# Retention outputs of a hybrid diffusion layer: the norm's small statistics move to GpSimd, and one of two decayed queries moves to VectorE

## The chip, the cores and the metric

The kernel runs on all 8 cores of one Trainium2 chip as one program; cores do not talk to each other. Each core takes one batch element and one half of its 4096 latent tokens (the second half is handed over reversed, so that both halves run the same program). The metric is the device time of the slowest core in microseconds (us). Lower is better. In this text PE is TensorE, DVE is VectorE, ACT is ScalarE, POOL is GpSimd and SP is SyncE.

## What is computed

The layer is an adaLN-modulated norm, an input projection whose columns feed two head groups (four gated DeltaNet heads and four retention heads), an output projection with a gated residual, and a SwiGLU block. The change touches only the outputs of the retention heads. Cut to that part, the reference is:

```python
def head_group_norm(t, g):
    mu = jnp.mean(t, axis=-1, keepdims=True)
    var = jnp.mean(jnp.square(t - mu), axis=-1, keepdims=True)
    return (t - mu) * lax.rsqrt(var + NORM_EPS) * g

def step(R, xs):                       # retention, one chunk, one direction
    q_c, k_c, v_c = xs
    o = jnp.einsum('bhik,bhkv->bhiv', q_c * xi[..., None], R)
    R = g_chunk * R + jnp.einsum('bhjk,bhjv->bhkv', k_c * zeta[..., None], v_c)
    return R, o

r_f = retention_chunkwise(rq, rk, rv, lg[0])
r_b = to_bwd(retention_chunkwise(to_bwd(rq), to_bwd(rk), to_bwd(rv), lg[1]))
o_ret = head_group_norm(r_f + r_b, ret_norm_g) * jax.nn.silu(rg)
```

So the queries are needed in two decayed copies, one per direction (`q_c * xi`), and each output row of 128 numbers is normalized with its own mean and variance.

## The kernel before

The kernel works in stages: adaLN and the first norm, the four DeltaNet heads (to about 900 us), the retention heads, and from about 1188 us the output projection and the SwiGLU block. The retention heads are done two at a time, in two passes `p = 0, 1`. A pass first builds the states (`*_sums`) and then the outputs (`*_outs`). The outputs are the place of the change.

Every engine runs a program of its own, written by hand in a fixed order, and engines meet only at semaphores (`wait_ge`, `then_inc`). An `*_outs` function is a loop of rounds `i = 0 .. NO + 2` with `NO = 8`. In a round the engines work on different blocks (256 tokens by 2 heads) in a software pipeline: round `i` projects and rotates the queries of block `i`, makes scores and outputs' inputs for block `i - 1`, and outputs, norm and gate for block `i - 2`. One block passes these steps, with the names that rows of the trace show:

- PE projects queries into a PSUM bank; DVE multiplies them with the rotary tables (`rts<-bank,cs_sb`, four instructions); POOL adds the halves (`qtok<-rts`, two instructions). PE turns keys and queries around into PSUM bank 4; ACT copies both to SBUF (`kqT<-bank`).
- POOL makes the two decayed queries from `kqT` and the decay table `arow` (rows `q<-kqT,arow`, signal `r_q01`). PE makes scores; DVE multiplies them with the decay mask (`qkm<-bank,Dsum`). POOL decays keys (`kd<-kown,kds`), DVE carries the backward state on (`S1f`).
- PE sums the output rows (`pe_rows`: from `qkm`, and from the two decayed queries with the two states; rows `bank<-vown,qkm`, `bank<-S0b,q`, `bank<-S1b,q`). ACT copies them (`of<-bank`) and squares them (`vring<-bank`).
- DVE reduces both to sums per row (`rst<-of`, `rst<-vring`). Three DVE instructions on 128x4 numbers (`rst<-rst`) make mean, squared mean and variance. ACT turns that into 1/sqrt by a logarithm and an exponential (`rst<-rst`, two instructions, behind a table load). DVE normalizes (`of<-of,rst`, four instructions), POOL multiplies with the gate (shown as `vring<-of,rzs`; it writes `ry`), PE turns the result (`bank<-idb,vring`), ACT writes it to `yT`.

In its round DVE has the order rotary, state, reductions, `qkm`, variance, normalize. POOL has the order decayed queries, `qtok`, `kd`, gate; in rounds 2, 4 and 6 of pass 1 it also issues two weight transfers each for the later SwiGLU block (`hT<-w_fi`), and in round 7 of pass 0 two for `rwq`. ACT has the order output copies (`of`, square), `kqT`, SiLU of the gate, state copy, `yT`, logarithm and exponential. The last rounds of pass 0 also hold PE's key and value projections of pass 1 (`bank<-rwk,hT`), and the last rounds of pass 1 hold the output projection. In rounds 0 to 3 of pass 1 DVE has an instruction that scales output weights (`rwk<-hT,csmf,g`).

Most instructions go through helper functions, so a row's line is that of a helper (L122 is `tensor_tensor`, L107 `matmul`), and the tile names tell the instructions apart.

Of the kernel before, what the change touches and what calls it, by code (L numbers as in the profile page):

```python
# [10 lines left out]
ALU = mybir.AluOpType  # L11

CTX, LAT, DM, HD, C = 256, 4096, 1024, 128, 128
# [192 lines left out]
def build():  # L206
# [20 lines left out]
    def sig(name):  # L227
        return Signal(top.enter_context(nc.semaphore(name)))
# [4 lines left out]
    with top:  # L233
        banks = [top.enter_context(nc.psum_tensor("bank%d" % i, [128, 512], F32)) for i in range(8)]

        def bank16(i):
            return banks[i][:, :].bitcast(BF16)
# [96 lines left out]
        arow = SB(esE, "arow", [128, 2, 4, 128], F32)  # L334
# [6 lines left out]
        q01 = [SB(esE, "q01%d" % i, [128, 2, 4, 128], BF16) for i in range(2)]  # L341
# [49 lines left out]
        r_k = sig("r_k"); r_v = sig("r_v"); r_rot = sig("r_rot"); r_kt = sig("r_kt"); r_kd = sig("r_kd"); r_vt = sig("r_vt"); r_kv = sig("r_kv")  # L391
        r_S0 = sig("r_S0"); r_S0b = sig("r_S0b"); r_S1 = sig("r_S1"); r_S1b = sig("r_S1b")
        r_q = sig("r_q"); r_z = sig("r_z"); r_qrot = sig("r_qrot"); r_qt = sig("r_qt"); r_zs = sig("r_zs"); r_tr = sig("r_tr"); r_kq = sig("r_kq")
        r_kd1 = sig("r_kd1"); r_kv1 = sig("r_kv1"); r_q01 = sig("r_q01"); r_qk = sig("r_qk"); r_qkm = sig("r_qkm"); r_o = sig("r_o")
        r_of = sig("r_of"); r_sum = sig("r_sum"); r_var = sig("r_var"); r_rs = sig("r_rs"); r_xn = sig("r_xn"); r_y = sig("r_y"); r_yp = sig("r_yp"); r_yT = sig("r_yT")
        d_row = sig("d_row"); d_wo = (d_xt + d_adw)[0:8]; d_ob = [sig("d_ob%d" % i) for i in range(2)]; wo_dve = yp.later();
        d_x1 = [sig("d_x1%d" % i) for i in range(8)]; x1p = xp.later(); x1_ok = inv.later(); f_rstd = dec.later(); f_xn = m_ok.later()
# [91 lines left out]
        NO = len(outs)  # L489
# [715 lines left out]
        def pe_rows(pe, p, n):  # L1205
            c0 = outs[n] - OWN0
            pe.wait_ge(*r_q01.at(p, n))
            pe.wait_ge(*r_S0b.at(p, OWN1 - 1))
            if n == 0:
                pe.wait_ge(*r_S1.at(p, "far"))  # L1210
            else:
                pe.wait_ge(*r_of.at(p, n - 1))
            if n >= 2:
                pe.wait_ge(*r_yT.at(p, n - 2))
            pe.wait_ge(*r_S1b.at(p, outs[n]))
            pe.wait_ge(*r_qkm.at(p, n))
            for jj in range(2):
                for h in range(2):
                    o = banks[7][:, (2 * jj + h) * 128:(2 * jj + h + 1) * 128]
                    pe.matmul(o, qkm[:, 2 * jj + h, :], vown[:, c0 + jj, h, :], True, False)  # L1220
                    pe.matmul(o, q01[n % 2][:, 0, 2 * jj + h, :], S0b[:, c0 + jj, h, :], False, False)
                    m = pe.matmul(o, q01[n % 2][:, 1, 2 * jj + h, :], S1b[n % 2][:, jj, h, :], False, True)
            m.then_inc(*r_o.up((p, n)))
# [13 lines left out]
        def pe_turns(pe, p, n):  # L1237
            c0 = outs[n] - OWN0
            if n >= 1:
                pe.wait_ge(*r_kq.at(p, n - 1))  # L1240
            else:
                pe.wait_ge(*r_S0.at(p, OWN1 - 1))
            pe.wait_ge(*r_qt.at(p, n))
            for g in range(4):
                pe.transpose(bank16(4)[:, g * 128:(g + 1) * 128], kown[:, c0 + g // 2, g % 2, :], idb[:])
            for g in range(4):
                m = pe.transpose(bank16(4)[:, (4 + g) * 128:(5 + g) * 128], qtok[:, g // 2, g % 2, :], idb[:])
            m.then_inc(*r_tr.up((p, n)))
# [1022 lines left out]
        def dve_outs(dve, p):  # L2271
            for i in range(NO + 3):
                if i < NO:
                    if i == 0:
                        dve.wait_ge(*r_kt.at(p, NS - 1))
                    dve.wait_ge(*r_q.at(p, i))
                    dve_rope(dve, i % 2, banks[i % 2], outs[i]).then_inc(*r_qrot.up((p, i)))
                elif p == 0 and i < NO + 2:
                    dve_sumrope(dve, 1, i - NO)
                n = i - 1  # L2280
                if 0 <= n < NO:
                    dve.wait_ge(*r_kv1.at(p, n))
                    c0 = outs[n]
                    for c in (c0 + 1, c0):
                        if c - 1 < OWN0:
                            continue
                        if c == OWN1 - 1:
                            dve.wait_ge(*r_S1.at(p, "far"))
                        else:
                            dve.wait_ge(*r_S1.at(p, c))  # L2290
                            dve.wait_ge(*r_S1b.at(p, c + 1))
                        for h in range(2):
                            m = dve.scalar_tensor_tensor(S1f[(c - 1) % 2][:, h, :], S1f[c % 2][:, h, :], gC[:, 4 + 2 * p + h:5 + 2 * p + h],
                                                         banks[5][:, (2 * (c - c0) + h) * 128:(2 * (c - c0) + h + 1) * 128], ALU.mult, ALU.add)
                        m.then_inc(*r_S1.up((p, c - 1)))
                n = i - 2
                if 0 <= n < NO:
                    st = rst[n % 2]
                    dve.wait_ge(*r_of.at(p, n))
                    dve.tensor_reduce(st[:, 0, :], of[n % 2])  # L2300
                    dve.tensor_reduce(st[:, 1, :], osq).then_inc(*r_sum.up((p, n)))
                n = i - 1
                if 0 <= n < NO:
                    dve.wait_ge(*r_qk.at(p, n))
                    if p == 0 and n == 0:
                        dve.wait_ge(*rc_dve.at("Dsum"))
                    dve.tensor_tensor(qkm[:].rearrange("p (j h) x -> p j h x", j=2), banks[6][:, :].rearrange("p (j h x) -> p j h x", j=2, h=2),
                                      Dsum[:, 2 * p:2 * p + 2, :].unsqueeze(1).to_broadcast([128, 2, 2, 128]), ALU.mult).then_inc(*r_qkm.up((p, n)))
                n = i - 2
                if 0 <= n < NO:  # L2310
                    dve.wait_ge(*r_sum.at(p, n))
                    dve.tensor_scalar(st[:, 0, :], st[:, 0, :], 1.0 / HD, None, ALU.mult).then_inc(*r_var.up(("mean", p, n)))
                    dve.wait_ge(*r_var.at("mean", p, n))
                    dve.tensor_tensor(st[:, 2, :], st[:, 0, :], st[:, 0, :], ALU.mult).then_inc(*r_var.up(("m2", p, n)))
                    dve.wait_ge(*r_var.at("m2", p, n))
                    dve.scalar_tensor_tensor(st[:, 1, :], st[:, 1, :], 1.0 / HD, st[:, 2, :], ALU.mult, ALU.subtract).then_inc(*r_var.up((p, n)))
                n = i - 2
                if 0 <= n < NO:
                    st = rst[n % 2]
                    dve.wait_ge(*r_rs.at(p, n))  # L2320
                    for g in range(4):
                        m = dve.tensor_scalar(of[n % 2][:, g, :], of[n % 2][:, g, :], st[:, 0, g:g + 1], st[:, 3, g:g + 1], ALU.subtract, ALU.mult)
                    m.then_inc(*r_xn.up((p, n)))
                if p and 0 <= i < 4:
                    if i == 0:
                        dve.wait_ge(*r_v.at(1, NS - 1))
                    dve_wo(dve, 4 + i)
                if p and i >= NO:
                    if i > NO + 1:
                        dve_h2T(dve, i - NO - 2)  # L2330
                    if i > NO:
                        dve_xn(dve, i - NO - 1)
                    dve_x1(dve, i - NO)
# [247 lines left out]
        def pool_decayed(pool, p, i):  # L2581
# [4 lines left out]
            c0 = outs[i] - OWN0  # L2586
            pool.tensor_tensor(kd[i % 2][:], kown[:, c0:c0 + 2, :, :], kds[:, 1, p, :, :].unsqueeze(3).to_broadcast([128, 2, 2, 128]), ALU.mult).then_inc(*r_kd1.up((p, i)))

        def pool_outs(pool, p):
            pool_decayed(pool, p, 0)  # L2590
            for i in range(NO + 3):
                n = i - 1
                if 0 <= n < NO:
                    pool.wait_ge(*r_kq.at(p, n))
                    pool.wait_ge(*rc_dve.at("arow"))
                    for d in range(2):
                        m = pool.tensor_tensor(q01[n % 2][:, d, :, :].rearrange("p (j h) x -> p j h x", j=2), kqT[n % 2][:, 1, :, :].rearrange("p (j h) x -> p j h x", j=2),
                                               arow[:, d, 2 * p:2 * p + 2, :].unsqueeze(1).to_broadcast([128, 2, 2, 128]), ALU.mult)
                    m.then_inc(*r_q01.up((p, n)))
                if i < NO:  # L2600
                    pool.wait_ge(*r_qrot.at(p, i))
                    r = rts[i % 2]
                    pool.tensor_tensor(qtok[:, :, :, 0:64], r[:, 0], r[:, 1], ALU.subtract)
                    pool.tensor_tensor(qtok[:, :, :, 64:128], r[:, 2], r[:, 3], ALU.add).then_inc(*r_qt.up((p, i)))
                if i + 1 < NO:
                    pool_decayed(pool, p, i + 1)
                n = i - 2
# [172 lines left out]
```

## Time and profile before

| What | Value |
|---|---|
| time, 3 runs | median 1717.57 us (1715.1 to 1850.06) |
| the profiled execution | 1714.57 us |
| its span, slowest core (core 0) | 1713.0 us; the other cores 1703.3 to 1711.0 us |
| PE busy | 1550.3 us (91%) |
| DVE busy | 1006.4 us (59%) |
| ACT busy | 782.1 us (46%) |
| POOL busy | 614.6 us (36%) |
| chain that ended last | PE 27%, DMA 3%, all others under 1% |

The profile is one execution of the program, seen on its slowest core. Busy times are per engine over the whole span, so they average stages with different limits. The retention outputs take two stretches of about 71 us each, near 957 to 1028 us (pass 0) and 1092 to 1163 us (pass 1).

### The profile page before, as it was taken

The page shows a single profiled execution, that of the slowest core. Times are in us where ns is not written, and L with a number is a line of the kernel's source. Part 1 is how long each engine was busy: PE and PEld are TensorE (multiplying, and loading weights), DVE is VectorE, ACT ScalarE, POOL GpSimd, SP SyncE. Part 2 cuts the span into 40 slices and gives each one's busy share as a digit, 9 for nine tenths or more (in the row PEclk, how much of TensorE's full clock was granted, in tenths as well). Part 3 has the DMA queues.
Part 4 walks back from the last instruction along what each step waited for, and adds up shares of the span by engine and source line. Part 5 has one row for each costly group of instructions (what it writes and reads, how often), then busy time and mean ns, then how long its engine had stood idle before and what let it go on. Part 6 is the DMA issues. An engine that isn't in the chain of part 4 may idle for free. (4 is left out here: it accounts for less than half of the span.)

```text
span 1713.0 us, 35678 instructions; the slowest of 8 cores (1703.3 to 1713.0 us)
## 1 busy us (share of the span) xinstructions
PE 1550.3 (91%) x14174; PEld 977.9 (57%) x14174; DVE 1006.4 (59%) x2568; ACT 782.1 (46%) x2199; POOL 614.6 (36%) x843
## 2 busy tenths in 40 slices
PE   6698899999999998998979869867989999999998
PEld 1465576667666766556767758753434444444443
DVE  0583678987898789755765784895443232232212
ACT  0563456675666566443443562474331342342211
POOL 1231454455445443323346767681110120120110
PEclk9799999999999999999999999988999999999999
DMA  9851001000100000236212222252998797796791
GB/s 270 263 143 13 8 8 14 8 2 8 14 8 2 2 8 26 87 97 153 87 27 29 26 25 75 74 69 102 199 204 152 124 124 123 123 121 101 111 110 50
DMA packets 155685, 136.67 MB, mean 80 GB/s; under 512 B 22272, under 2 KB 138624, under 8 KB 155520
## 3 DMA queue, kind: packets, MB, share of 16 engines
q0 software_dynamic: 117808, 55.68, 27.8%
q1 hardware_dynamic: 37712, 78.70, 13.8%
q8 instruction: 114, 1.87, 0.4%
q14 instruction: 51, 0.42, 0.1%
HBM read 181.65 MB, written 8.39 MB: 111 GB/s over the span
## 5 line engine op out<-in xcount | busy, mean ns | idle before, releaser
L138 DVE CAST_PREDICATED yT<-lm,bank 128x256 bf16<-128x256 uint8 (+1 forms) x728 | 281.5, 409 | 120.1 <-PE bank L107 118.1
L107 PE MATMUL bank<-yT,hT 128*128 128x512 bf16 x1408 | 312.8, 383 | 10.2 <-DMA hT<-w_fi 8.2
L107 PEld LDWEIGHTS bank<-yT,hT 128*128 128x128 bf16 x1408 | 137.9, 99 | 178.7 <-issue 20.0
L147 POOL DMA_DIRECT2D hT<-w_fi x88 | 77.9, 890 | 403.1 <-PE bank L107 403.1
L107 PE MATMUL bank<-hT,wqk 128*128 128x512 bf16 (+2 forms) x736 | 199.2, 367 | 0.6 <-DVE kT L132 0.6
L107 PEld LDWEIGHTS bank<-yT,Xs 128*128 128x128 bf16 x1248 | 106.0, 98 | 102.4 <-ACT Xs L116 58.3
L116 ACT CAST Xs<-bank 128x128 bf16<-128x128 f32 x624 | 143.1, 271 | 46.4 <-PE bank L107 41.8
L107 PE MATMUL bank<-yT,Xs 128*128 128x64 bf16 x1248 | 145.7, 195 | 14.9 <-ACT Xs L116 13.6
L113 ACT ACTIVATE sg<-bank 128x512 bf16<-128x512 f32 x88 | 52.4, 597 | 225.6 <-PE bank L107 225.4
L122 DVE TENSOR_TENSOR hT<-bank,sg 128x512 bf16<-128x512 f32 x64 | 44.2, 691 | 170.6 <-PE bank L107 144.0
L107 PE MATMUL bank<-yT,Mn 128*128 128x64 bf16 x1248 | 125.3, 196 | 10.7 <-DVE yT L138 3.4
L107 PE MATMUL bank<-rwk,hT 128*128 128x256 bf16 x1088 | 129.7, 278 | 2.9 <-ACT vring L116 2.6
L116 ACT CAST yT<-bank 128x256 bf16<-128x256 f32 (+2 forms) x188 | 86.3, 460 | 89.1 <-PE bank L107 87.2
L107 PE MATMUL bank<-Xs,yT 128*128 128x64 bf16 x1040 | 123.5, 194 | 0.0
L107 PEld LDWEIGHTS bank<-rwk,hT 128*128 128x128 bf16 x1088 | 106.3, 100 | 16.5 <-ACT vring L116 2.9
L107 PE MATMUL bank<-wfo,hT 128*128 128x512 bf16 x512 | 115.7, 379 | 0.0
L107 PEld LDWEIGHTS bank<-yT,Mn 128*128 128x128 bf16 x1248 | 82.4, 99 | 48.5 <-DVE yT L138 30.9
L107 PE MATMUL bank<-yT,g 128*128 128x512 bf16 (+2 forms) x400 | 103.2, 380 | 0.2
L122 POOL TENSOR_TENSOR Ks<-ktg,neG 128x256 bf16<-128x256 bf16 x104 | 63.7, 612 | 110.5 <-DVE ktg L119 105.8
L122 DVE TENSOR_TENSOR rts<-bank,cs_sb 128x256 f32<-128x256 f32 x200 | 70.7, 416 | 47.6 <-PE bank L107 47.5
L113 ACT ACT_TABLE_LOAD x72 | 92.4, 1283 | 7.6 <-PE bank L107 5.3
L107 PEld LDWEIGHTS bank<-Xs,yT 128*128 128x128 bf16 x1040 | 80.3, 98 | 25.1 <-issue 0.3
(249 smaller groups left out, 3367.4 us busy)
## 6 DMA issues: line engine op xcount, KB each, us to landing
hT<-w_fi POOLq DMA_DIRECT2D x88, 512.0 KB, 9.7
xt<-xs SPq DMA_DIRECT2D x34, 512.0 KB, 8.1
ob<-w_fo SPq DMA_DIRECT2D x22, 512.0 KB, 7.9
hT<-ada_w SPq DMA_DIRECT2D x8, 1024.0 KB, 16.5
kT<-ada_w SPq DMA_DIRECT2D x8, 1024.0 KB, 6.6
vtok<-ada_w SPq DMA_DIRECT2D x8, 1024.0 KB, 6.6
out<-ob SPq DMA_DIRECT2D x16, 512.0 KB, 2.9
wqk<-w_in POOLq DMA_DIRECT2D x16, 256.0 KB, 5.6
```

The costliest lines, as they stand in the source:

```text
L107: return self.carry(self.real.matmul(out, lhsT, rhs, start=start, stop=stop)) if self.real else Nothing()
L113: return self.carry(self.real.activation(out, in_, func, **kw)) if self.real else Nothing()
L116: return self.carry(self.real.copy(out, in_)) if self.real else Nothing()
L122: return self.carry(self.real.tensor_tensor(out, a, b, op)) if self.real else Nothing()
L138: return self.carry(self.real.copy_predicated(out, mask, data)) if self.real else Nothing()
L147: return self.real.dma_start(out=out, in_=in_)
```

## The change

Three instructions of DVE in each round (mean, squared mean, variance of the norm) become four of POOL, in a new function `pool_variance`, between `qtok` and `kd`. (DVE's last one did two operations at once; POOL scales the sum of squares with an instruction of its own and then subtracts.) Of POOL's two decayed queries one stays; the other is made by DVE, from the PSUM bank in which PE turned the queries instead of from `kqT`, with a signal of its own, `r_q1`. PE waits for it ahead of the output rows, and ahead of writing to bank 4 again.

```diff
         def pe_rows(pe, p, n):
             c0 = outs[n] - OWN0
             pe.wait_ge(*r_q01.at(p, n))
+            pe.wait_ge(*r_q1.at(p, n))
...
             if n >= 1:
                 pe.wait_ge(*r_kq.at(p, n - 1))
+                pe.wait_ge(*r_q1.at(p, n - 1))
...
                 n = i - 1
                 if 0 <= n < NO:
+                    dve.wait_ge(*r_kq.at(p, n))
+                    dve.wait_ge(*rc_dve.at("arow"))
+                    for d in (1,):
+                        m = dve.tensor_tensor(q01[n % 2][:, d, :, :].rearrange("p (j h) x -> p j h x", j=2), bank16(4)[:, 512:1024].rearrange("p (j h x) -> p j h x", j=2, h=2),
+                                              arow[:, d, 2 * p:2 * p + 2, :].unsqueeze(1).to_broadcast([128, 2, 2, 128]), ALU.mult)
+                    m.then_inc(*r_q1.up((p, n)))
...
-                n = i - 2
-                if 0 <= n < NO:
-                    dve.wait_ge(*r_sum.at(p, n))
-                    dve.tensor_scalar(st[:, 0, :], st[:, 0, :], 1.0 / HD, None, ALU.mult).then_inc(*r_var.up(("mean", p, n)))
-                    dve.wait_ge(*r_var.at("mean", p, n))
-                    dve.tensor_tensor(st[:, 2, :], st[:, 0, :], st[:, 0, :], ALU.mult).then_inc(*r_var.up(("m2", p, n)))
-                    dve.wait_ge(*r_var.at("m2", p, n))
-                    dve.scalar_tensor_tensor(st[:, 1, :], st[:, 1, :], 1.0 / HD, st[:, 2, :], ALU.mult, ALU.subtract).then_inc(*r_var.up((p, n)))
...
+        def pool_variance(pool, p, n):
+            st = rst[n % 2]
+            pool.wait_ge(*r_sum.at(p, n))
+            pool.tensor_scalar(st[:, 0, :], st[:, 0, :], 1.0 / HD, None, ALU.mult).then_inc(*r_var.up(("mean", p, n)))
+            pool.tensor_scalar(st[:, 1, :], st[:, 1, :], 1.0 / HD, None, ALU.mult)
+            pool.wait_ge(*r_var.at("mean", p, n))
+            pool.tensor_tensor(st[:, 2, :], st[:, 0, :], st[:, 0, :], ALU.mult).then_inc(*r_var.up(("m2", p, n)))
+            pool.wait_ge(*r_var.at("m2", p, n))
+            pool.tensor_tensor(st[:, 1, :], st[:, 1, :], st[:, 2, :], ALU.subtract).then_inc(*r_var.up((p, n)))
...
-                    for d in range(2):
+                    for d in range(1):
...
+                if 0 <= i - 2 < NO:
+                    pool_variance(pool, p, i - 2)
                 if i + 1 < NO:
                     pool_decayed(pool, p, i + 1)
```

What stands on DVE in one round of pass 0, before (an instruction's form and its count; `q` is the decayed query, `vring` as a source is the squares):

```order
L122 TENSOR_TENSOR rts<-bank,cs_sb 128x256 x4
L132 SCALAR_TENSOR_TENSOR S1f<-S1f,gC,bank 128x128 x4
L135 TENSOR_REDUCE rst<-of 128x4
L135 TENSOR_REDUCE rst<-vring 128x4
L122 TENSOR_TENSOR qkm<-bank,Dsum 128x512
L128 TENSOR_SCALAR rst<-rst 128x4
L122 TENSOR_TENSOR rst<-rst 128x4
```

and in the same round now:

```order
L122 TENSOR_TENSOR rts<-bank,cs_sb 128x256 x4
L132 SCALAR_TENSOR_TENSOR S1f<-S1f,gC,bank 128x128 x4
L135 TENSOR_REDUCE rst<-of 128x4
L135 TENSOR_REDUCE rst<-vring 128x4
L122 TENSOR_TENSOR q<-bank,arow 128x512
L122 TENSOR_TENSOR qkm<-bank,Dsum 128x512
L129 TENSOR_SCALAR of<-of,rst 128x128 x4
```

The second decayed query now stands ahead of `qkm`, and the normalizing follows `qkm` directly. On POOL the same round before was:

```order
L122 TENSOR_TENSOR q<-kqT,arow 128x512 x2
L122 TENSOR_TENSOR qtok<-rts 128x4x64 x2
L122 TENSOR_TENSOR kd<-kown,kds 128x512
L122 TENSOR_TENSOR vring<-of,rzs 128x512
```

and now is:

```order
L122 TENSOR_TENSOR q<-kqT,arow 128x512
L122 TENSOR_TENSOR qtok<-rts 128x4x64 x2
L128 TENSOR_SCALAR rst<-rst 128x4 x2
L122 TENSOR_TENSOR rst<-rst 128x4 x2
L122 TENSOR_TENSOR kd<-kown,kds 128x512
L122 TENSOR_TENSOR vring<-of,rzs 128x512
```

One large instruction left POOL, and four small ones stand between `qtok` and `kd`, where POOL waits for DVE's reductions. PE, ACT and SP keep their instructions and order.

## Rows read from the trace of the kernel before

**Rows 1.** Stretches of both output loops: us, then busy time per engine (count), PEclk.
```profile
957.00:1028.00 71.00, 52.72 (x560) 44.93 (x559) 56.03 (x150) 46.53 (x82) 47.72 (x51) 0.96 0.24 30
1092.00:1163.00 71.00, 52.53 (x493) 42.80 (x491) 60.37 (x138) 45.07 (x77) 52.63 (x52) 0.86 0.39 60
```

**Rows 2.** Timeline of DVE, one round: start us, duration us, instruction, [idle before <-releaser].
```profile
983.36 1.41 DVE L122 TENSOR_TENSOR rts<-bank,cs_sb 128x256 f32<-128x256 f32 x4
...
985.91 0.68 DVE L135 TENSOR_REDUCE rst<-of 128x4 f32<-128x512 f32 x1
...
987.10 0.68 DVE L122 TENSOR_TENSOR qkm<-bank,Dsum 128x512 bf16<-128x512 f32 x1
987.70 0.61 DVE L128 TENSOR_SCALAR rst<-rst 128x4 f32<-128x4 f32 x1
988.34 0.96 DVE L122 TENSOR_TENSOR rst<-rst 128x4 f32<-128x4 f32 x1
989.33 0.17 DVE L132 SCALAR_TENSOR_TENSOR rst<-rst 128x4 f32<-128x4 f32 x1
990.01 1.12 DVE L129 TENSOR_SCALAR of<-of,rst 128x128 f32<-128x128 f32 x4 [0.51 <-ACT rst L113]
991.04 1.41 DVE L122 TENSOR_TENSOR rts<-bank,cs_sb 128x256 f32<-128x256 f32 x4
```

**Rows 3.** Timeline of POOL, the same round.
```profile
983.52 1.15 POOL L122 TENSOR_TENSOR vring<-of,rzs 128x512 bf16<-128x512 f32 x1 [1.92 <-DVE of L129]
984.63 2.28 POOL L122 TENSOR_TENSOR q<-kqT,arow 128x512 bf16<-128x512 bf16 x2
986.87 1.41 POOL L122 TENSOR_TENSOR qtok<-rts 128x256 bf16<-128x256 f32 x2
988.23 1.05 POOL L122 TENSOR_TENSOR kd<-kown,kds 128x512 bf16<-128x512 bf16 x1
```

**Rows 4.** Timeline of ACT, the same round, to the table load of the next.
```profile
984.49 1.28 ACT L113 ACT_TABLE_LOAD   x1
...
987.17 1.28 ACT L113 ACT_TABLE_LOAD   x1
...
989.53 0.44 ACT L113 ACTIVATE rst<-rst 128x4 f32<-128x4 f32 x2 [1.07 <-DVE rst L132]
...
992.17 1.28 ACT L113 ACT_TABLE_LOAD   x1
```

**Rows 5.** All instructions on `rst`: count, duration ns min/median/max, first and last start.
```profile
L128 DVE TENSOR_SCALAR rst<-rst x16: 159/614/1791, 971.8 to 1169.8; 128x4 f32<-128x4 f32 x16
L122 DVE TENSOR_TENSOR rst<-rst x16: 161/637/959, 972.5 to 1170.0; 128x4 f32<-128x4 f32 x16
L132 DVE SCALAR_TENSOR_TENSOR rst<-rst x16: 161/164/962, 973.2 to 1170.2; 128x4 f32<-128x4 f32 x16
```

**Rows 6.** Near prices: POOL on small tiles, and DVE from a bf16 bank.
```profile
63.99 0.19 POOL L129 TENSOR_SCALAR nss<-nss 128x4 f32<-128x4 f32 x1 [7.58 <-ACT nsq L113]
64.27 1.01 POOL L122 TENSOR_TENSOR nss<-nss,mhalf 128x4 f32<-128x4 f32 x1
...
L122 POOL TENSOR_TENSOR oacc<-oacc,otmp 128x128 f32<-128x128 f32 x64 | 29.1, 455 | 86.1 <-DVE oacc L122 81.3 <-ACT otmp L113 4.2
...
L122 DVE TENSOR_TENSOR vtok<-bank,nk 128x512 bf16<-128x512 bf16 x32 | 21.8, 683 | 0.0
```

**Rows 7.** A round of pass 1 with weight transfers on POOL: the issue, and DVE's normalizing.
```profile
1132.87 1.82 POOL L147 DMA_DIRECT2D hT<-w_fi  x2
...
1139.87 1.12 DVE L129 TENSOR_SCALAR of<-of,rst 128x128 f32<-128x128 f32 x4 [0.51 <-ACT rst L113]
```

**Rows 8.** Timeline of PE: waits for `qkm`, for the gated row, for the decayed queries.
```profile
987.84 0.23 PE L107 MATMUL bank<-vown,qkm 128*128 128x128 bf16 x1 [1.61 <-DVE qkm L122]
...
1027.95 0.61 PE L110 MATMUL bank<-idb,vring 128*128 128x128 bf16 x4 [4.18 <-POOL vring L122]
...
1137.24 0.27 PE L107 MATMUL bank<-vown,qkm 128*128 128x128 bf16 x1 [2.77 <-POOL q L122]
```

**Rows 9.** The chain that ended last, in order of time, from 900 to 1250 us.
```profile
1187.34 0.52 DVE yT L129 x2
1187.85 0.60 issue
1188.46 32.61 PE bank L107 x144
...
1233.29 22.42 DMA hT<-w_fi
```

More of the change, by code:

```diff
@@ L393, in build @@
         r_q = sig("r_q"); r_z = sig("r_z"); r_qrot = sig("r_qrot"); r_qt = sig("r_qt"); r_zs = sig("r_zs"); r_tr = sig("r_tr"); r_kq = sig("r_kq")
-        r_kd1 = sig("r_kd1"); r_kv1 = sig("r_kv1"); r_q01 = sig("r_q01"); r_qk = sig("r_qk"); r_qkm = sig("r_qkm"); r_o = sig("r_o")
+        r_kd1 = sig("r_kd1"); r_kv1 = sig("r_kv1"); r_q01 = sig("r_q01"); r_q1 = sig("r_q1"); r_qk = sig("r_qk"); r_qkm = sig("r_qkm"); r_o = sig("r_o")
         r_of = sig("r_of"); r_sum = sig("r_sum"); r_var = sig("r_var"); r_rs = sig("r_rs"); r_xn = sig("r_xn"); r_y = sig("r_y"); r_yp = sig("r_yp"); r_yT = sig("r_yT")
@@ L2303, in dve_outs @@
                 if 0 <= n < NO:
+                    dve.wait_ge(*r_kq.at(p, n))
[4 more added lines that the diff above has]
+                    m.then_inc(*r_q1.up((p, n)))
+                n = i - 1
+                if 0 <= n < NO:
                     dve.wait_ge(*r_qk.at(p, n))
```

## The prediction

> **What bounds the kernel now.** I read the page first: PE is busy for 91% of the span and every other engine is far below. That says little about this change, so I went to the busy time by stretch for the two output loops [rows 1]. There PE is busy only 52.72 and 52.53 us of 71, DVE 56.03 and 60.37 us, and no engine is full. The limit must be a loop of waits through several engines.
>
> The timelines of one round of pass 0 show it. DVE starts the rotary of one round at 983.36 and of the next at 991.04: 7.68 us per round, in which DVE waits once, 0.51 us for ACT's 1/sqrt [rows 2]. PE waits 1.61 us per round for DVE's `qkm` [rows 8]. POOL works 5.76 us and then waits 1.92 us for DVE [rows 3]. ACT waits 1.07 us for DVE's variance and for nothing else: its own work is 7.68 - 1.07 = 6.61 us [rows 4]. So DVE sets the pace, and ACT comes close behind.
>
> Part of DVE's time is no work. The three variance instructions take 0.61, 0.96 and 0.17 us [rows 2], though the shortest of each kind takes 0.16 us [rows 5]. The first ends at 988.31, as POOL's `qtok` ends (986.87 + 1.41 = 988.28); the second ends at 989.30, as POOL's `kd` ends (988.23 + 1.05 = 989.28) [rows 2, 3]. They are held until POOL's running instruction is over. `qkm` and the reductions beside POOL are not held. From the start of the first (987.70) to the end of the last (989.50) is 1.80 us, of which 0.49 us is work.
>
> **The change part by part.** *DVE loses* 16 variances, each the 1.80 us of such a round, and *gains* 16 decayed queries. Their kind (bf16 from PSUM times a table in SBUF, 128x512) has a near row, 683 ns, and `qkm` of the same shape takes 0.68 us, about 0.60 from start to start [rows 2, 6]. I take 0.60.
>
> *POOL loses* one of two decayed queries, 1.12 us of 2.28 [rows 3], and *gains* four small instructions. A TENSOR_SCALAR on 128x4 takes 0.19 us, and the next instruction, which waits for it, starts 0.28 us after it [rows 6]. A plain TENSOR_TENSOR of that size has no row. From below: as much as the TENSOR_SCALAR, 0.19. From above: 1.01, which is the same size with the power function [rows 6]; and a 128x128 one with an ordinary operation takes only 0.455 us [rows 6], which bounds it better. I take 0.2 to 0.25, nearest to the small TENSOR_SCALAR, since four columns are near no work. The variance is then 0.15 + 0.19 (two scalings, the second overlapping) + 0.22 + 0.09 (wait) + 0.22 = about 0.9 us; from the bounds 0.81 to 2.45.
>
> *One plain round, walked with these numbers* (time 0 is DVE's rotary, as 983.36 is now). DVE's reductions end at 3.82 (one starts at 985.91, is 0.68 long, and the second starts 0.60 later [rows 2]). The decayed query starts at 3.74, `qkm` at 4.34 and ends at 5.02; before it ended at 4.42. POOL: gate to 1.27, one decayed query to 2.4, `qtok` to 3.8. So POOL is free just as the sums arrive, and does the variance from 3.89 to 4.79, then `kd` to 5.83. ACT: its logarithm's table is loaded at 987.17 + 1.28, that is at 5.09 [rows 4]; this is after the variance, so the 1/sqrt is there at 5.09 + 0.44 = 5.53. DVE could normalize at 5.57. But now POOL's `kd` runs beside that instruction, which it never did before, and the normalizing reads and writes SBUF only, like the held TENSOR_SCALAR on `rst`. I expect it to be held to 5.86 and to hand over 1.03 us later (991.04 - 990.01 [rows 2]), at 6.89. Without the hold it would be 6.6, and there ACT's 6.61 is the floor. PE's rows start 0.6 later in the round, at 5.08, and ACT copies them at 5.95; that loop through PE and ACT comes to 6.7. I take 6.83: **0.85 us saved per plain round**, paid by the held variance, less the new query. If the small instructions cost 0.455 each, the round is 7.3 and 0.4 is saved.
>
> The Trainium skill, SBUF — State Buffer, section "Who interferes with whom", says that VectorE instructions in a two-port mode, or with two SBUF inputs, and GpSimd's share one port pair, and that the second to issue fully blocks. By that rule the trace's held variance agrees (0.61 and 0.96 us for 0.16 us of work), the new query with its one SBUF input is not held, and the normalizing is held behind `kd`; the sum with it is the 6.83 above, without it 6.6 to 6.7.
>
> *Pass 0.* Rounds 3 to 6 are plain: 4 x 0.85 = 3.4. Round 2, the first with a variance, is bound by PE in part: 0.65. From round 7 on PE's work for the next pass decides (PE waits only for `qkm` and, once, for the gated row [rows 8]). There the new query stands ahead of `qkm` twice, in rounds 7 and 8: -1.2. The last variance runs with no cover: DVE would do it in 0.6 us, POOL in 0.9: -0.3. Sum 2.55.
>
> *Pass 1.* Round 2: 0.65. Rounds 3 and 5 (each behind a weight issue) run along POOL: issue 1.83, query, `qtok`, `kd`, all with DVE's variance held behind them. Before, normalizing ended 8.12 us after the issue began (1140.99 - 1132.87 [rows 7]). Now 1.83 + 1.12 + 1.36 + 0.9 + 1.04 + 0.03 + 1.12 = 7.4: 0.7 each. Round 4 is less held today: 0.65. Round 6 plain: 0.85. Round 7, with no `kd` but an issue: 0.3. The last variance: -0.3. PE's waits for POOL's queries (2.77 us in a round with an issue [rows 8]) shrink, but PE has slack there behind DVE. Sum 3.55.
>
> *Behind it.* The chain that ended last has PE from 1188.46, then weights landing [rows 9]; these transfers are issued behind PE's progress, so they move with it, and nothing is given back. Total 2.55 + 3.55 = **6.1 us**. Against the profiled execution: span 1713.0 - 6.1 = 1706.9, time 1714.57 - 6.1 = 1708.5. The median shown is 3.0 us above that execution, its lowest run 0.5 us; I put the forecast between, at 1710.
>
> **The rivals.**
> *A: the small instructions on POOL are dear.* At the power function's 1.01 us the variance is 2.45 us: 1.55 more than in my sum, on the loop in all 11 rounds with a gain above, and in the two tails: 13 x 1.55 = 20 us more, so 1714.57 - 6.1 + 20 = 1728, slower than before. It turns from gain to loss where the variance costs 0.9 + 6.1 / 13 = 1.4 us. For it: GpSimd's spans are rough, and only a TENSOR_SCALAR row exists at this size. Against: 0.455 us at 32 times the size.
> *B: nothing happens.* ACT, not DVE, takes over: if the hold on the normalizing is longer than one `kd`, or ACT's copies come behind PE's later rows, the round stays near 7.4 and only the held part of the issue rounds is won, about 2 us: 1713 to 1715.
> *C: more than forecast.* Normalizing is not held and PE, which waits less, keeps its clock: the granted clock is 0.96 and 0.86 of full in the two stretches [rows 1]. Each round 6.6 (0.25 more, 9 rounds, 2 us), and of pass 1's loss (at most 0.14 x 71 = 10 us, mostly where PE is not on the path) I allow up to 3 us: 1704 to 1706.
> *D: the shorter round shifts the loads.* If the weights' landing did not move with PE, the gain would vanish in the later stage: 1714 to 1717.
>
> The Trainium skill, GPSIMD Engine Reference, section "Performance versus the Vector engine", gives about 2.6 cycles per element and two software dispatch hops for GpSimd. By that, four elements cost next to nothing beside the dispatch, which speaks against A; the measured 0.19 us at 128x4 agrees.
>
> **How the numbers follow.** My case 0.58, A 0.08 (with its milder half, 1.4 to 1.7 us of variance, near 1716 to 1719), B 0.14, C 0.14, D 0.06. The range 1704 to 1717 takes in my case with the runs' own scatter (1714.57, 1715.1 and 1717.57 before), B, C and D, and leaves A's far end and the far end of C out. A measurement here tells about 2% (34 us) from no change; no case reaches 34 us on either side except an accident outside the sum: faster 0.01, within 2% 0.98, slower 0.01.
>
> **What would show each step.** In the profile of the changed kernel: DVE's 128x4 rows gone and 16 rows `q<-bank,arow` of about 0.68 us; POOL's `rst` rows near 0.2 us, from the first to the last under 1.0 us; the round in pass 0 at 6.8 instead of 7.68 us; the first of the normalizing rows longer than 0.34 us and ending behind `kd`; ACT's wait for the variance gone; PE's wait for `qkm` about 0.8 us instead of 1.61. PE's block from 1188.46 should begin near 1182.4. The prediction is wrong if POOL's small rows exceed 0.5 us, if DVE's new query is stretched beside POOL, or if the round is set by another wait than these.

## The result, and the profile after

The changed kernel takes 1709.45 us (median of 5 runs, 1708.64 to 1710.51) against 1716.1 us before (median of 4 runs beside it). The ratio on record is 0.9951, 95% interval 0.9928 to 0.9975; the two medians alone give 0.9961, inside it. Run again later beside the experiments it came to 0.9955 (0.9942 to 0.9968). So it is faster by about 0.5%, and on the 2% scale it is the same. The forecast was 1710.0. (Executions in which the four cores of one die ran slower, at a lower clock, are left out of all ratios and medians, and such cores out of the traces' readings.)

| What | before | after |
|---|---|---|
| span of the profiled execution, slowest core | 1713.0 (core 0) | 1708.6 (core 3) |
| DVE busy | 1006.4 | 991.1 us (58%) |
| POOL busy, instructions | 614.6 | 608.8 us (36%), 891 |
| ACT busy, PE busy | 782.1, 1550.3 | 783.0, 1550.9 us |

The slowest core is now another, so one span against one span says little. Its line in the view of all cores:

```profile
core 3: 1708.6 us, clock 0.962
```

Before, the eight cores were between 1703.3 and 1713.0 us; now core 3 alone is above 1704. I therefore measure the change over a **stretch** that holds all of it: from DVE's first `qkm` of pass 0 to PE's first SwiGLU matmul (`bank<-yT,hT`), on each core, as the mean of eight. Its start is not moved by the change: from the rotary ahead of it to that first `qkm` core 0 takes 3.58 us before and 3.59 us after.

| Part of the stretch (us, mean of 8 cores) | before | after | gained | forecast |
|---|---|---|---|---|
| pass 0, first `qkm` to first normalizing | 8.91 | 7.58 | 1.33 | 0.65 |
| pass 0, first to last normalizing | 51.41 | 50.76 | 0.65 | 3.4 - 1.5 = 1.9 |
| last normalizing of pass 0 to first `qkm` of pass 1 | 76.11 | 75.81 | 0.30 | 0 |
| pass 1, first `qkm` to first normalizing | 9.86 | 7.56 | 2.30 | 0.65 |
| pass 1, first to last normalizing | 58.94 | 55.16 | 3.78 | 2.9 |
| last normalizing to SwiGLU | 17.77 | 17.87 | -0.10 | 0 |
| all | 223.00 | 214.73 | 8.3 | 6.1 |

What each engine does in the two loops, changed kernel, core 3, the windows that answer to [rows 1]:

```profile
951.00:1022.00 71.00, 55.36 (x572) 47.67 (x572) 51.93 (x139) 49.12 (x86) 47.33 (x77) 0.93 0.28 31
1085.00:1156.00 71.00, 55.65 (x519) 44.73 (x520) 53.91 (x134) 46.84 (x82) 52.37 (x75) 0.86 0.40 63
```

DVE is at 51.93 and 53.91 us of 71 where it was at 56.03 and 60.37: no engine is near full over a whole loop, and waits still set the pace. ACT is the fullest in the plain rounds: it is busy 13.18 of the 13.91 us from 986.23 to 1000.14. The waits are seen in two rounds of pass 0. DVE, core 3 (compare [rows 2]):

```profile
982.58 0.68 DVE L122 TENSOR_TENSOR q<-bank,arow 128x512 bf16<-128x512 bf16 x1
983.18 0.68 DVE L122 TENSOR_TENSOR qkm<-bank,Dsum 128x512 bf16<-128x512 f32 x1
985.20 1.11 DVE L129 TENSOR_SCALAR of<-of,rst 128x128 f32<-128x128 f32 x4 [1.34 <-ACT rst L113]
986.23 1.41 DVE L122 TENSOR_TENSOR rts<-bank,cs_sb 128x256 f32<-128x256 f32 x4
...
990.57 0.68 DVE L122 TENSOR_TENSOR qkm<-bank,Dsum 128x512 bf16<-128x512 f32 x1
991.82 1.12 DVE L129 TENSOR_SCALAR of<-of,rst 128x128 f32<-128x128 f32 x4 [0.57 <-ACT rst L113]
992.86 1.41 DVE L122 TENSOR_TENSOR rts<-bank,cs_sb 128x256 f32<-128x256 f32 x4
...
999.11 1.12 DVE L129 TENSOR_SCALAR of<-of,rst 128x128 f32<-128x128 f32 x4 [1.24 <-ACT rst L113]
1000.14 1.08 DVE L122 TENSOR_TENSOR rts<-bank,cs_sb 128x256 f32<-128x256 f32 x3
```

The rounds are 992.86 - 986.23 = 6.63 us and 1000.14 - 992.86 = 7.28 us in turn, where all were 7.68. The 128x4 instructions are gone from DVE, and the new query takes 0.68 us with 0.60 from start to start. The variance on POOL (compare [rows 3]), and the tile's instructions over the whole span (compare [rows 5]):

```profile
988.63 1.41 POOL L122 TENSOR_TENSOR qtok<-rts 128x256 bf16<-128x256 f32 x2
990.14 0.41 POOL L128 TENSOR_SCALAR rst<-rst 128x4 f32<-128x4 f32 x2
990.51 0.48 POOL L122 TENSOR_TENSOR rst<-rst 128x4 f32<-128x4 f32 x2
990.95 1.04 POOL L122 TENSOR_TENSOR kd<-kown,kds 128x512 bf16<-128x512 bf16 x1
```

```profile
L129 DVE TENSOR_SCALAR of<-of,rst x64: 331/341/566, 971.1 to 1162.5; 128x128 f32<-128x128 f32 x64
L128 POOL TENSOR_SCALAR rst<-rst x32: 210/220/233, 969.7 to 1160.5; 128x4 f32<-128x4 f32 x32
L122 POOL TENSOR_TENSOR rst<-rst x32: 190/201/203, 970.1 to 1161.0; 128x4 f32<-128x4 f32 x32
```

The whole variance is 990.99 - 990.14 = 0.85 us. ACT, the same two rounds (compare [rows 4]), and PE (compare [rows 8]):

```profile
990.05 1.28 ACT L113 ACT_TABLE_LOAD   x1
991.35 0.44 ACT L113 ACTIVATE rst<-rst 128x4 f32<-128x4 f32 x2
...
994.64 1.28 ACT L113 ACT_TABLE_LOAD   x1 [0.47 <-PE bank L107]
995.94 0.60 ACT L113 ACTIVATE rzs<-bank 128x512 bf16<-128x512 f32 x1
...
997.34 1.28 ACT L113 ACT_TABLE_LOAD   x1
998.63 0.44 ACT L113 ACTIVATE rst<-rst 128x4 f32<-128x4 f32 x2
```

```profile
983.92 0.23 PE L107 MATMUL bank<-vown,qkm 128*128 128x128 bf16 x1 [1.07 <-DVE qkm L122]
...
991.30 0.23 PE L107 MATMUL bank<-vown,qkm 128*128 128x128 bf16 x1 [1.93 <-DVE qkm L122]
...
992.65 2.78 PE L107 MATMUL bank<-rwq,hT 128*128 128x256 bf16 x24
```

ACT no longer waits for the variance. Its first table load of the second round waits for PE: the 16 gate matmuls are the first two thirds of the block at 992.65, and the load starts at 994.64. From there ACT runs without a gap to 1/sqrt at 998.63, and the normalizing of 999.11 waits for it. The block at 992.65 stands behind the output rows (991.30), these behind `qkm` (990.57), that behind the rotary of 986.23, and that behind the normalizing of 985.20. So there is a loop over two rounds through DVE, PE and ACT: 999.11 - 985.20 = 13.91 us. It was not in the forecast.

The first rounds with a variance gained most. DVE there in pass 1, before (core 0):

```profile
1108.22 0.69 DVE L122 TENSOR_TENSOR qkm<-bank,Dsum 128x512 bf16<-128x512 f32 x1 [0.40 <-PE bank L107]
1108.83 0.63 DVE L128 TENSOR_SCALAR rst<-rst 128x4 f32<-128x4 f32 x1
1109.49 0.64 DVE L122 TENSOR_TENSOR rst<-rst 128x4 f32<-128x4 f32 x1
1110.17 0.96 DVE L132 SCALAR_TENSOR_TENSOR rst<-rst 128x4 f32<-128x4 f32 x1
1111.64 1.12 DVE L129 TENSOR_SCALAR of<-of,rst 128x128 f32<-128x128 f32 x4 [0.51 <-ACT rst L113]
```

and after (core 3):

```profile
1103.28 0.68 DVE L122 TENSOR_TENSOR q<-bank,arow 128x512 bf16<-128x512 bf16 x1
1103.88 0.68 DVE L122 TENSOR_TENSOR qkm<-bank,Dsum 128x512 bf16<-128x512 f32 x1
1105.29 1.33 DVE L129 TENSOR_SCALAR of<-of,rst 128x128 f32<-128x128 f32 x4 [0.73 <-ACT rst L113]
```

Here all three variance instructions were held: 2.30 us from 1108.83 to 1111.13, against 1.80 us in a plain round, and the new query runs in a gap (0.40 us here, 0.83 us in pass 0) in which DVE had waited for PE anyway. From the start of `qkm` to the normalizing it is 1.41 us instead of 3.42.

### The profile page after: what moved, and what is told of

It is laid out like the page before. It is cut to its first block and busy times, and to the rows that moved or that the text cites. A ratio compares the mean times of both kernels' runs of the same rounds, so it can differ in the third digit from the quotient of the medians.

```text
span 1708.6 us, 35695 instructions; the slowest of 8 cores (1695.5 to 1708.6 us)
## 1 busy us (share of the span) xinstructions
PE 1550.9 (91%) x14174; PEld 980.6 (57%) x14174; DVE 991.1 (58%) x2536; ACT 783.0 (46%) x2199; POOL 608.8 (36%) x891
```

## The experiments

All ratios are against the kernel before, run beside each on the same chip; the stretch is the one defined above.

| Kernel | time, us | ratio (95%) | stretch | four plain rounds of pass 0 |
|---|---|---|---|---|
| before | 1715.7 to 1716.4 | 1 | 223.0 | 30.7 |
| after | 1709.45 | 0.9951 (0.9928 to 0.9975) | 214.7 | 28.0, three cores 29.7 |
| variance alone | 1715.9 | 0.9993 (0.9982 to 1.0004) | 223.1 | 30.0 |
| query alone | 1708.7 | 0.9955 (0.9938 to 0.9971) | 215.9 | 28.1, five cores 29.6 |
| one query for both | 1705.4 | 0.9935 (0.9920 to 0.9951) | 211.1 | 27.1 |
| query on both engines | 1718.5 | 1.0012 (1.0001 to 1.0024) | 226.3 (from the added instruction) | 31.5 |
| after + four more small | 1720.6 | 1.0026 (1.0014 to 1.0038) | 227.9 | 30.9 |
| after + gates early, from round 2 | 1706.9 | 0.9945 (0.9927 to 0.9962) | 214.8 | 27.1 |
| after + gates early, from round 3 | 1706.8 | 0.9943 (0.9928 to 0.9959) | 212.9 | 27.1 |
| the same again | 1705.8 | 0.9939 (0.9925 to 0.9954) | 212.9 | 27.1 |
| query alone + gates from round 3 | 1707.3 | 0.9947 (0.9932 to 0.9963) | 215.2 | 28.1 |
| gates from round 3, last rounds as before | 1704.4 | 0.9931 (0.9918 to 0.9944) | 211.6 | 27.1 |
| after, again | 1707.6 | 0.9955 (0.9942 to 0.9968) | 215.3 (cores 4 to 7) | 28.0, one of these four 29.7 |

Where no core has a long round among the four, the stretch repeats well: the two runs of the kernel with gates from round 3 differ by 0.01 us in it and by 1.0 us in time. The changed kernel repeats less well: its cores 4 to 7 had 214.4 us the first time and 215.3 the second, so differences of about 1 us against it are not settled by one profile. In the kernel with the query on both engines the added instruction starts where `qkm` started, so its stretch is counted from there.

**Each half alone.** The variance goes to POOL and both queries stay there:

```diff
-                    for d in range(1):
+                    for d in range(2):
```

(and DVE's query and its signal are gone).

> One half of the change alone: mean, square and variance on POOL, both decayed queries still on POOL. Theory 1 (POOL's order decides; the two halves need each other): POOL is in the gate row to 1.27 us of the round, two queries to 3.5, qtok to 4.9, the variance to 5.8, kd to 6.85; the normalizing is held behind kd and hands over at 7.9, so a plain round takes 7.9 instead of 7.68 us, and the time is 1717 to 1720 us, 0 to 3 us above before. Theory 2 (taking the held 128x4 instructions off VectorE is the whole gain, wherever the query is made): rounds of 7.0 us and 1708 to 1711 us.

The other half keeps the variance on DVE and moves the query:

```diff
-                if 0 <= i - 2 < NO:
-                    pool_variance(pool, p, i - 2)
```

> The other half alone: one decayed query on VectorE from PSUM, the variance still three instructions of VectorE. Theory 1: POOL is done with kd at 4.8 us of the round, before VectorE reaches the variance at 4.94, so the 128x4 instructions run unheld in about 0.2 us each, the 1/sqrt follows, and a round is 7.0 to 7.1 us, 0.1 to 0.2 above the whole change: 1709.5 to 1712.5 us; the three instructions show 0.16 to 0.2 us in plain rounds. Theory 2 (the variance's move is what gains): the query only adds 0.6 us to VectorE, rounds of 7.6 us or more, 1716 us or above.

Moving the variance alone gives nothing: 223.1 against 223.0 us, and 1715.9 us. (The first theory was right that it does not gain, but put too high a price on it: a plain round is 7.51 us, not 7.9, and the time is below its 1717 us. The rounds around the plain ones give their 0.7 us back.) Moving the query alone gives 7.1 of the 8.3 us, in plain rounds of 7.03 us as expected; five of its cores have one round of 8.4 to 8.5 us besides. DVE with the variance alone moved, core 0, and POOL beside it:

```profile
985.27 1.33 DVE L129 TENSOR_SCALAR of<-of,rst 128x128 f32<-128x128 f32 x4 [1.84 <-ACT rst L113]
986.53 1.41 DVE L122 TENSOR_TENSOR rts<-bank,cs_sb 128x256 f32<-128x256 f32 x4
```

```profile
982.53 1.41 POOL L122 TENSOR_TENSOR qtok<-rts 128x256 bf16<-128x256 f32 x2
983.91 0.41 POOL L128 TENSOR_SCALAR rst<-rst 128x4 f32<-128x4 f32 x2
...
984.71 1.04 POOL L122 TENSOR_TENSOR kd<-kown,kds 128x512 bf16<-128x512 bf16 x1
```

POOL comes to the variance only at 983.91, behind two queries and `qtok`, so DVE waits for 1/sqrt (1.84 us) instead of being held in the variance: a wait takes the place of the hold, and the round is 986.53 - 979.01 = 7.52 us (979.01 is the rotary before). With the query alone moved, DVE core 0 and then POOL:

```profile
976.44 0.16 DVE L128 TENSOR_SCALAR rst<-rst 128x4 f32<-128x4 f32 x1
976.63 0.16 DVE L122 TENSOR_TENSOR rst<-rst 128x4 f32<-128x4 f32 x1
...
983.47 0.54 DVE L128 TENSOR_SCALAR rst<-rst 128x4 f32<-128x4 f32 x1
```

```profile
975.27 1.03 POOL L122 TENSOR_TENSOR kd<-kown,kds 128x512 bf16<-128x512 bf16 x1
...
982.94 1.04 POOL L122 TENSOR_TENSOR kd<-kown,kds 128x512 bf16<-128x512 bf16 x1
```

POOL's `kd` ends at 976.30, ahead of DVE's 976.44, and the variance costs its bare 0.16 us each; in the next round `kd` ends at 983.98 and one instruction is held until 984.01. So the hold goes away without moving the variance, as soon as POOL has one large instruction less.

**What the query costs on each engine.** One kernel is the kernel before with one query on POOL, used for both directions (it leaves out the second direction's decay, so its numbers are not the reference's); the other adds a query-like instruction on DVE and leaves POOL both:

```diff
-                    m = pe.matmul(o, q01[n % 2][:, 1, 2 * jj + h, :], S1b[n % 2][:, jj, h, :], False, True)
+                    m = pe.matmul(o, q01[n % 2][:, 0, 2 * jj + h, :], S1b[n % 2][:, jj, h, :], False, True)
```

> The kernel before, but POOL makes only the first decayed query and PE uses it with both states; VectorE makes none. The second direction's decay is left out, so this is POOL's relief without VectorE's payment. Theory 1 (the gain comes from POOL finishing kd before VectorE reaches the variance): kd ends at 4.8 us of the round, the first variance instruction is held only to there, and a plain round is 6.7 to 6.9 us instead of 7.68; the stretch from the first qkm to the first SwiGLU matmul, 223.0 us before, is 212 to 215 us, and the time 1706 to 1709.5 us. What it is below the query-only kernel (215.9 us) is the price of VectorE's query, 1 to 3 us. Theory 2 (POOL's length is of no account, only VectorE's own work is): 223 us and 1716 us.

> The kernel before, with one more VectorE instruction of the query's kind and length ahead of qkm (its result is written over by qkm); POOL still makes both queries. Nothing is left out. Theory 1 (VectorE's variance waits for POOL's qtok and kd anyway): the added 0.60 us takes the place of most of the held time; the first variance instruction starts at 4.97 instead of 4.34 us, is held to the end of kd at 5.9, and a plain round is 7.9 us, 0.2 and not 0.6 above before; the stretch is 225 to 228 us, 1718 to 1722 us. Theory 2 (VectorE is a plain serial bound and the variance's long rows are only how it runs there): 0.6 us in each of 14 rounds, stretch 231 to 232 us, 1724 to 1727 us.

Both first theories held; the stretch of the first kernel, 211.1 us, is even below its range. DVE with one query for both (core 0):

```profile
985.27 0.51 DVE L128 TENSOR_SCALAR rst<-rst 128x4 f32<-128x4 f32 x1
```

(POOL's `kd` ends at 985.75 there, and this one instruction is held until then) and with the query on both engines (core 0):

```profile
979.79 0.68 DVE L122 TENSOR_TENSOR qkm<-bank,arow 128x512 bf16<-128x512 bf16 x1
...
981.11 0.90 DVE L128 TENSOR_SCALAR rst<-rst 128x4 f32<-128x4 f32 x1
```

This gives the account of the whole change. Taking one query from POOL: 211.1 - 223.0 = -11.9 us, in rounds of 6.77 us. Adding it on DVE: 215.9 - 211.1 = +4.8 us, above the 1 to 3 us expected; some 0.9 us of it is the long round on five cores, which the kernel with one query has on none. Moving the variance, once the query has left: 214.7 - 215.9 = -1.1 us. Sum -8.3 us (rounded terms). The last term is the least sure: three cores of the changed kernel have the long round against five, and it is no larger than the 0.9 us by which the changed kernel's own stretch differed between two profiles. Where POOL keeps both queries, DVE's extra 0.6 us costs only 226.3 - 223.0 = 3.3 us, and a plain round 7.89 against 7.68: it eats up time in which DVE would have been held. So DVE's instruction is cheap exactly where the hold is, and the gain is POOL's relief.

**Is POOL on the path again?** The changed kernel with four repeats of the squared mean, a further 1.1 us on POOL:

```diff
+            for again in range(4):
+                pool.tensor_tensor(st[:, 2, :], st[:, 0, :], st[:, 0, :], ALU.mult).then_inc(*r_var.up((again, p, n)))
+                pool.wait_ge(*r_var.at(again, p, n))
```

> The whole change with the squared mean computed four times more (same result), each waiting for the one before: about 1.0 us more on POOL between the reductions and the variance. Theory 1 (the variance on POOL lies on the loop, as the prediction walked it): every one of some 13 rounds with a variance is about 1 us longer, 1720 to 1723 us. Theory 2 (ACT's table load ends later than the variance, 0.3 us in short and 1.0 us in long rounds, so most of it is hidden): 0.2 to 0.5 us per round, 1712 to 1716 us.

The addition costs 227.9 - 214.7 = 13.2 us of stretch and about 11 us of time, and ends above the kernel before. That is what the first rival's arithmetic gives (1.1 x 13 = 14.3). A plain round became 0.7 us longer for the 1.1 us (30.9 against 28.0 in four), so POOL has a slack of at most some 0.4 us. A dearer variance would have turned the gain into a loss: as an estimate, at 12 us per us, 8.3 us are gone at some 0.7 us more.

**The loop over two rounds.** If the late gates make every second round long, then 8 of a round's 16 gate matmuls, put ahead of the output rows where PE waits for `qkm`, should even the rounds out:

```diff
+                    if i >= 2:
+                        pe_retgates(pe, p, i, 1)
                 if 0 <= i - 2 < NO:
                     pe_rows(pe, p, i - 2)
...
-                    pe_retgates(pe, p, i)
+                    if i < 2:
+                        pe_retgates(pe, p, i, 1)
+                    pe_retgates(pe, p, i, 0)
```

> The whole change, and PE does the first eight of the sixteen gate matmuls of a round ahead of the output rows, where it waits 1.2 to 1.9 us for qkm. Theory 1 (after the change a loop over two rounds sets the pace: qkm, output rows, gate matmuls, SiLU on ACT behind its table load, second table load, logarithm, normalizing: 13.9 us per two rounds): the gates come 0.87 us earlier, plain rounds go from 6.95 to 6.7 to 6.85 us, and 1 to 2.5 us are won against the whole change: 1707 to 1708.5 us. Theory 2 (ACT's own work, 6.61 us, or the hold behind kd sets the pace): no change, 1709 to 1710 us.

The four plain rounds come to 27.1 us on all cores instead of 28.0 or 29.7, but the stretch stays at 214.8. Round 2 is now longer (8.30 instead of 7.58 us to the first normalizing in pass 0, 8.35 instead of 7.56 in pass 1), since there the gates delay the rows. The rounds of pass 0 behind the four plain ones are also longer, 23.2 instead of 22.1 us; the cause of that stays open. From round 3 on only:

> The whole change with half of the gate matmuls ahead of the output rows from round 3 on (the first rounds, where PE has no wait to fill, keep their order). Theory 1 (the two-round loop through PE's gates was worth about 0.2 us a round, and round 2 gave it back in the kernel that moved the gates from round 2 on): stretch 212.5 to 213.8 us against 214.7 of the whole change, 1706.5 to 1708.5 us. Theory 2 (what the plain rounds win is given back at the end of each pass, by PE at its lower clock): stretch 214.5 to 215 us, 1709 us.

DVE of this kernel, core 3:

```profile
982.15 1.42 DVE L122 TENSOR_TENSOR rts<-bank,cs_sb 128x256 f32<-128x256 f32 x4
...
987.75 1.12 DVE L129 TENSOR_SCALAR of<-of,rst 128x128 f32<-128x128 f32 x4 [0.58 <-ACT rst L113]
988.78 1.41 DVE L122 TENSOR_TENSOR rts<-bank,cs_sb 128x256 f32<-128x256 f32 x4
...
995.61 1.41 DVE L122 TENSOR_TENSOR rts<-bank,cs_sb 128x256 f32<-128x256 f32 x4
```

The rounds are 6.63 and 6.83 us (6.94 the one before), where the changed kernel had 6.63 and 7.28: the gates' place in PE's order made most of the long round. The stretch is 212.9. The size is now near the forecast's 6.83 us, but its cause is another. `kd` holds nothing here (the four normalizing instructions take 1.12 us), and DVE waits for ACT in both rounds, 0.58 and 0.79 us. ACT of the same core:

```profile
987.27 0.45 ACT L113 ACTIVATE rst<-rst 128x4 f32<-128x4 f32 x2
...
990.12 1.28 ACT L113 ACT_TABLE_LOAD   x1
...
992.81 1.28 ACT L113 ACT_TABLE_LOAD   x1
994.10 0.45 ACT L113 ACTIVATE rst<-rst 128x4 f32<-128x4 f32 x2
```

Its two 1/sqrt are 994.10 - 987.27 = 6.83 us apart, and it is busy 13.18 of the 13.46 us from 982.15 to 995.61. So ACT's own work, 6.61 us a round by the forecast's count, is what is left as the limit.

The same on the kernel with the query alone moved:

> The query on VectorE, the variance left on VectorE, and the gate matmuls as in the kernel that moves them from round 3 on. If the variance's move is worth as little as the query-only kernel says (1.1 us of the stretch), this is 213.5 to 215.5 us of stretch and 1707.5 to 1710 us; if VectorE's own 7.0 us of work and wait per round is the bound without the variance's move, the gates bring nothing here: 215.5 to 216 us, 1710 us.

It gains 0.6 us of stretch there, but not in a plain round, which is 7.03 us with and without the early gates, as the second reading had it: what went is the one long round on five cores. The two kernels with early gates differ by 215.2 - 212.9 = 2.3 us, and no core has the long round in either: this is what moving the variance is worth once PE's loop is out of its way, and it is better founded than the 1.1 us above.

**The end of a pass.** Pass 0 gained 2.1 us in its four plain rounds (30.7 to a mean of 28.65) but only 0.65 from first to last normalizing: 1.4 us went back. PE there, changed kernel, core 3:

```profile
1005.21 0.29 PE L107 MATMUL bank<-vown,qkm 128*128 128x128 bf16 x1 [3.08 <-DVE qkm L122]
```

The wait was 2.48 us before: the new query stands ahead of `qkm`, and PE has nothing else to do. I took early gates from round 3 and put the last block's second query back on POOL, and the variance of the last two blocks back on DVE:

```diff
-                    for d in range(1):
+                    for d in range(2 if n == NO - 1 else 1):
...
+                if NO - 2 <= n < NO:
+                    dve.wait_ge(*r_sum.at(p, n))
+                    dve.tensor_scalar(st[:, 0, :], st[:, 0, :], 1.0 / HD, None, ALU.mult).then_inc(*r_vd.up(("mean", p, n)))
```

> The kernel with half of the gate matmuls early from round 3 on, but in the last rounds of a pass, where POOL has nothing else to do and so holds nothing, the work goes back: POOL makes both queries of the last block, and VectorE the variance of the last two blocks. Theory 1 (the change costs 0.6 us for the query ahead of the last qkm and 0.3 us for each uncovered variance): the stretch from the first qkm to the first SwiGLU matmul falls from 212.9 us by 1 to 2 us to 211 to 212 us, 1705 to 1707 us. Theory 2 (PE hides these at the end of a pass): 212.5 to 213 us, 1706.8 us.

> The same kernel as the one with the gates moved from round 3 on, run beside the whole change on one chip: 1705 to 1708 us, 1.5 to 2.5 us below the whole change. If the 1.8 us of its shorter stretch were lost later, it would be level with it.

> The changed kernel again, for the comparison on one chip: 1708.5 to 1710.5 us, stretch 214.7 us.

The two moves were undone together, so which of them counts is not shown. The stretch falls from 212.9 to 211.6, by 1.3 us, in pass 0: from first to last normalizing it is 47.99 instead of 49.54 us. (Pass 1 won 0.3 there and lost 0.5 behind it.) This kernel is the fastest: 1704.4 us, all four of its runs (1701.3 to 1705.3) below all four of the changed kernel beside it (1707.4 to 1709.2). Against its parent with early gates the times alone do not decide (the intervals overlap); the stretch does.

## Why the prediction came out as it did

*The bound.* Right for the kernel before. No engine was full, DVE set the pace, part of its time was a hold behind POOL, and ACT came close behind. One query less on POOL gives rounds of 6.77 us. After the change ACT sets it: DVE waits for ACT's 1/sqrt in every plain round (1.34, 0.57 and 1.24 us above), and in the long ones ACT waits for PE's gates. The forecast named "the round is set by another wait than these" as a sign of being wrong, and this sign came.

*Paid by the held variance.* The step that failed is the cause given for the 0.85 us per plain round. I booked the gain to the variance's move (its 1.80 us, less the query's 0.60), and POOL's lost query only as the room that lets it happen. Alone, that move is worth nothing (223.1 against 223.0 us), because POOL, with two queries, reaches the variance too late. The query's departure from POOL is worth 11.9 us, of which DVE gives 4.8 back. The forecast of the time did not suffer, because with both moves made the walk of the round is the same whichever is credited.

*Prices.* The query was 0.60 us from start to start, as taken. The variance was 0.85 us on POOL against 0.9, so the first rival (1.4 us or more) is out, though its slope was right: 1.1 us more cost 13.2 us of stretch.

*The plain round.* 6.83 us forecast. Two errors met in it. The hold behind `kd` was priced at some 0.23 us a round and costs nothing in these rounds; without it the walk gives 6.6, and the short rounds are 6.63. The loop through DVE, PE's gate matmuls and ACT's two table loads was left out; with it every second round is 7.3 to 7.5 us, and pass 0's four were 28.0 us on five cores and 29.7 on three. The saving was 2.1 us, not 3.4. On the three, and on no other core, the granted clock falls there and a round of 9 us follows. Core 4:

```profile
976.36 0.23 PE L107 MATMUL bank<-vown,qkm 128*128 128x128 bf16 x1 [2.20 <-DVE qkm L122]
```

```profile
976.70:980.30 3.60, 3.60 (x31) 3.15 (x28) 3.50 (x12) 2.32 (x4) 1.81 (x3) 0.53 0.02 5
```

(The second line is laid out as in [rows 1].) PE had waited 2.20 us just before; then the clock is 0.53 of full, which is nearly all of the stretch at the lower of its two levels (1.2 GHz), and DVE's rotaries are at 977.82 and 986.84. Core 0 had the same wait without the fall, so what decides it is open. Over the whole stretch the granted clock is that of before (0.92 to 0.93 on the eight cores, both times), so the third rival's help from the clock is not seen; its unheld normalizing is.

*The normalizing held behind `kd`.* Seen in some rounds, and smaller. Where 1/sqrt is ready before `kd` ends, the four take 1.33 us instead of 1.12, and the first is up to 566 ns long against a median of 341. In many rounds of the changed kernel 1/sqrt comes after `kd` and nothing is held. By the Trainium skill, SBUF — State Buffer, section "Who interferes with whom", the second to issue on the shared port pair is fully blocked. The variance behind POOL (0.54 us for 0.16) agrees, and the query from PSUM (0.68 us) is not held. What a hold costs stands in the last section.

*First rounds.* 0.65 each forecast, 1.33 and 2.30 measured: the mis-sized term, by 2.3 us together. I priced them as bound by PE in part and did not walk them. In the trace of before DVE waited for PE's scores ahead of `qkm`, which shelters the new query, and all three variance instructions were held. This more than balanced the shortfall of 1.25 us in the rest of pass 0.

*End of a pass.* 1.5 us lost was forecast for pass 0, 1.4 measured, and undoing the moves there brings 1.55 back.

*Pass 1's rounds.* 2.9 us forecast, 3.78 measured. Rounds 3 to 6 gained 4.0 us (35.9 to 31.9) where 2.9 was forecast, and the rest lost 0.2 where 0 was.

*Behind it.* PE's SwiGLU block starts at 1179.28 on core 3; from there to the end of its span the eight cores take 525.6 us in the mean, against 524.8 before; single cores lie between 522 and 530, so the 0.8 us is within their scatter. So the gain is carried to the end, and the fourth rival is out. 8.3 us in the stretch became 6.7 us in the medians (8.6 in the later comparison), against 6.1 forecast. That the time came within 0.6 us of the forecast is in part luck: the plain rounds were priced too high, the first rounds and pass 1 too low, and the step between stretch and medians took off the rest. The second rival (nothing happens) is out, but its ingredient, ACT's chain taking over, is what lengthens every second round.

## What to carry to other kernels

When instructions of one engine are stretched behind another's, ask first what shortens the other engine's queue: taking one large instruction away from it can end the hold, and moving the stretched ones onto it can turn the hold into a wait of nearly the same length. Walk the first and the last rounds of a pipeline one by one, since an added instruction is free where its engine waits anyway and costs its full length where nothing covers it. Look for loops over two rounds whenever a saving makes a second engine wait for the first: here PE's order, changed by eight matmuls, made the rounds nearly even again. And when two counts of a round agree, look at which engine is waiting: 6.83 us was forecast from a hold of DVE and came from ACT's own work.

## What the runs showed of the hardware

A held DVE instruction ends just behind POOL's, not its own full length behind. With the variance alone moved, `kd` ends at 985.75; the four normalizing instructions began at 985.27 and took 1.33 us together. The first of them ended 0.08 us after `kd`. Had it needed its 0.34 us after `kd`, the four would have taken about 1.6 us (0.48 held + 1.12). The 128x4 ones end 0.03 us after POOL's, though they take 0.16 us alone. The forecast had begun the normalizing only behind `kd`.

POOL's instructions on 128x4 numbers cost 0.20 to 0.22 us each. So most of the 1.01 us of the same size with the power function [rows 6] goes with the function, not with the instruction.
